# Output and last gate/up columns of a 96-token expert piece in lanes of 64, 32 and 32 tokens

### What does this kernel compute?

```python
D_MODEL, D_FF, N_EXPERTS, TOP_K = 1024, 2816, 8, 2

def moe_swiglu(h, w_router, wg, wu, wd):
    t = h.reshape(-1, h.shape[-1])                      # 384 x 1024
    logits = t @ w_router
    top_logit, top_e = lax.top_k(logits, TOP_K)
    gates = jax.nn.softmax(top_logit, axis=-1)
    ...                                                 # rows sorted by expert
    def expert_block(args):
        xb, e = args
        return (jax.nn.silu(xb @ wg[e]) * (xb @ wu[e])) @ wd[e]
    ...
    y = jnp.zeros_like(t).at[tok_sorted].add(out[dest] * gate_sorted[:, None])
    return y.reshape(h.shape)
```

### Which lines change?

A 96-token piece was computed at full width in `hidden_rest` and `output` (one matmul of 96 tokens for each 256 or 512 columns), and in `hidden` with three lanes of 32 tokens and 384 columns beside a fourth lane of 32 for the last 128 columns of all three token groups. Now `hidden` joins the first two lanes into one of 64 tokens; `hidden_rest` works in lanes of 64 and 32 tokens on 192 columns and a third one for the last 64 columns; and `output` does columns 0 to 767 in lanes of 64 and 32 tokens, and columns 768 to 1023 in the last 32 rows of the array. So the last quarter of each result row lies on partitions 96 to 127 of the result tile. The indirect write of whole rows stays as it was for the first piece, and when it has landed, three more indirect writes of 256 columns each put the last quarter in place, for every expert (rows out of bounds where the piece isn't 96 wide). Their row numbers take some more small VectorE operations ahead of the first expert.

```diff
-YWRITES = 5
+YWRITES = 7
...
@@ hidden
                 elif w == 96:
-                    parts = ([(32 * n, 0, 32 * n, 32, 0, 384) for n in range(3)]
+                    parts = ([(0, 0, 0, 64, 0, 384), (64, 0, 64, 32, 0, 384)]
                              + [(96, P * n, 32 * n, 32, 384, P) for n in range(3)])
...
@@ hidden_rest
-                    width = 128 * halves(w)
+                    if w == 64:
+                        parts = [(64 * n, 0, 0, 64, 128 * n, 128) for n in range(2)]
+                    elif w == 96:
+                        parts = ([(0, 0, 0, 64, 0, 192), (64, 0, 64, 32, 0, 192)]
+                                 + [(96, 64 * n, 32 * n, 32, 192, 64) for n in range(3)])
+                    else:
+                        parts = [(0, 0, 0, P, 0, 256)]
...
-                            for lane in range(2 // halves(w)):
-                                last = mm(bank[lane * w:(lane + 1) * w, at:at + width], xe[:, i, k, 0:w], wt[:, k, lane * width:(lane + 1) * width],
-                                          start=(k == 0), stop=(k == KT - 1))
-                                if k == 0 and lane == 0:
+                            for row, col, x0, rows_, c0, cn in parts:
+                                last = mm(bank[row:row + rows_, at + col:at + col + cn], xe[:, i, k, x0:x0 + rows_], wt[:, k, c0:c0 + cn],
+                                          start=(k == 0 and col == 0), stop=(k == KT - 1 and (row < 96 or col == P)))
+                                if k == 0 and row == 0:
                                     settle(last)
...
@@ turn_rest
-                        rows_ = w * 2 // halves(w)
+                        at = 256 * (i % 2)
+                        if w == 96:
+                            tp(bank[:, at:at + w], sgm[0:w, HC % 2, i, 0:P], ident[0:w, 0:w])
+                            tp(bank[0:64, at + w:at + 2 * w], sgm[0:w, HC % 2, i, P:P + 64], ident[0:w, 0:w])
+                            for m in range(3):
+                                last = mm(bank[64:P, at + w + 32 * m:at + w + 32 * m + 32], sgm[w:P, HC % 2, i, 64 * m:64 * m + 64], ident[w:P, w:P],
+                                          start=True, stop=True)
+                            continue
...
+            OUT_96 = [(0, 0, 0, 0, 64, 0, 512), (0, 64, 0, 64, 32, 0, 512), (0, 96, 0, 0, 32, 768, 256), (0, 96, 256, 32, 32, 768, 256),
+                      (1, 0, 0, 0, 64, 512, 256), (1, 64, 0, 64, 32, 512, 256), (1, 96, 0, 64, 32, 768, 256)]
+
+            def output_96(bank0, bank1, a, wt, f):
+
+                for b, row, col, at, rows_, c0, cn in OUT_96:
+                    bank, full = (bank0, bank1)[b]
+                    last = mm(bank[row:row + rows_, col:col + cn], a[:, at:at + rows_], wt[:, c0:c0 + cn],
+                              start=(f == 0 and col == 0), stop=(f == FT - 1 and (b == 1 or row < 96 or col > 0)))
+                    if f == 0 and (b, row) == (0, 0):
+                        settle(last)
+                    if f == FT - 1 and row == 96 and (b == 1 or col > 0):
+                        last.then_inc(full, 1)
+                return last
...
@@ output
+                            if w == 96:
+                                last = output_96(banks[i, 0], banks[i, 1], act_of(f, i, w), wt[:, f % 2, :], f)
+                                continue
...
@@ VectorE, ahead of the experts (corner_f becomes corner_i)
+            v.tensor_scalar(is96, vsum, 1.0, None, ALU.is_equal)
+            for n in range(3):
+                v.tensor_scalar(corner_no[:, 8 * n:8 * n + 8], cnt_at, lane_row[n], NOROW, ALU.is_le, ALU.mult)
+                last = v.tensor_scalar(corner_f[:, 8 * n:8 * n + 8], base_at, lane_row[n], 4.0, ALU.add, ALU.mult)
+            then(last)
+            v.scalar_tensor_tensor(is96, vsum, 3.0, is96, ALU.is_equal, ALU.add)
+            then(v.tensor_tensor(corner_f, corner_f, corner_no, ALU.add))
+            for n in range(3):
+                last = v.scalar_tensor_tensor(corner_f[:, 8 * n:8 * n + 8], is96, -NOROW, corner_f[:, 8 * n:8 * n + 8], ALU.mult, ALU.add)
+            then(last)
+            then(v.tensor_scalar(corner_f, corner_f, NOROW + 3.0, None, ALU.add))
+            v.tensor_copy(corner_i, corner_f)
...
@@ GpSimd
-                g_.indirect_dma_start(y_rows, at_row(30 + 8 * i + e), yt[:, i, :], None,
-                                      bounds_check=ROWS - 1, oob_is_err=False).then_inc(y_written, 16)
+                whole = g_.indirect_dma_start(y_rows, at_row(30 + 8 * i + e), yt[:, i, :], None, bounds_check=ROWS - 1, oob_is_err=False)
+                whole.then_inc(y_whole if i == 0 else y_written, 16)
...
+            def write_corner(e, n):
+                g_.indirect_dma_start(y_quarters, at_row(88 + 8 * n + e), yt[:, 0, 256 * n:256 * n + 256], None,
+                                      bounds_check=4 * ROWS - 1, oob_is_err=False).then_inc(y_written, 16)
...
-                for i in range(NPIECE):
+                for i in reversed(range(NPIECE)):
                     write_out(e, i)
+                pool.wait_ge(y_whole, 16 * (e + 1))
+                for n in range(3):
+                    write_corner(e, n)
```

More of the change, by code:

```diff
@@ L81, in constants @@
                            np.where(upper > 0, 0.0, NEG), np.where(lower > 0, 0.0, NEG), upper - eye]
-                          + tabs + [np.stack([(i % 32 == s) for s in range(2)] + [i, i % 64, i // 64], axis=1).astype(np.float32),
+                          + tabs + [np.stack([(i % 32 == s) for s in range(2)] + [i, i % 64, i // 64]
+                                      + [np.where(i < 96, 4096, 32 * n + i - 96) for n in range(3)], axis=1).astype(np.float32),
                              np.tile(8.0 ** np.arange(NE), (P, 1)).astype(np.float32)],
@@ L114, in hybrid_trunk @@
         row_of, row64_of, lane64_of = (CST[:, 7 * P + 130 + n:7 * P + 131 + n] for n in range(3))
-        pow8 = CST[:, 7 * P + 133:7 * P + 133 + NE]
+        lane_row = [CST[:, 7 * P + 133 + n:7 * P + 134 + n] for n in range(3)]
+        pow8 = CST[:, 7 * P + 136:7 * P + 136 + NE]
         tri = [upper, lower]
@@ L239, in hybrid_trunk @@
         packed = small[:, 712:713]
+        corner_f = small[:, 720:744]
+        corner_no = small[:, 744:768]
+        is96 = small[:, 516:524]
         idxu = sb("idxu", [P, NT, 8], U32)
-        idx = sb("idx", [P, 88], I32)
+        idx = sb("idx", [P, 112], I32)
         dest_i, row_i, yrow_i, half_i, out_i = idx[:, 0:6], idx[:, 6:30], idx[:, 30:54], idx[:, 54:70], idx[:, 70:79]
+        corner_i = idx[:, 88:112]
         order_i = idx[:, 80:88]
@@ L276, in hybrid_trunk @@
         early_loaded, late_loaded = sems("early0", "early1", "early2"), sems("late0", "late1", "late2")
-        y_filled, = sems("y_filled")
+        y_filled, y_whole = sems("y_filled", "y_whole")
         xrow_loaded = [sem(f"xrow_loaded{i}") for i in range(NPIECE)]
@@ L408, in hybrid_trunk @@
         y_halves = y_rows.rearrange("r (h d) -> (r h) d", h=2)
+        y_quarters = y_rows.rearrange("r (h d) -> (r h) d", h=4)
         block = ctx.enter_context(nc.Block())
@@ L975, in turn_rest @@
                         w = pieces[i][1]
-                        rows_ = w * 2 // halves(w)
+                        at = 256 * (i % 2)
[6 more added lines that the diff above has]
+                            continue
                         for m in range(halves(w)):
-                            at = 256 * (i % 2) + m * rows_
-                            last = tp(bank[:, at:at + rows_], sgm[0:rows_, HC % 2, i, m * P:(m + 1) * P], ident[0:rows_, 0:rows_])
+                            last = tp(bank[:, at + m * P:at + m * P + P], sgm[:, HC % 2, i, m * P:(m + 1) * P], ident)
                     last.then_inc(full, 1)
+            OUT_96 = [(0, 0, 0, 0, 64, 0, 512), (0, 64, 0, 64, 32, 0, 512), (0, 96, 0, 0, 32, 768, 256), (0, 96, 256, 32, 32, 768, 256),
[10 more added lines that the diff above has]
+                return last
             def output(e, pieces):
```

### Where does the old version spend its time?

The page is one execution under the profiler, slowest core; times in us unless marked ns, Lnnn a source line. Parts: engine busy times, 40 slices in busy tenths (PEclk is TensorE's granted clock), DMA queues, the critical chain, the costliest instruction groups (busy, mean ns, idle before and its releaser), DMA issues.

```text
span 2168.6 us, 27378 instructions
## 1 busy us (share of the span) xinstructions
PE 1995.4 (92%) x11623; PEld 1279.1 (59%) x11623; DVE 448.3 (21%) x1088; ACT 385.6 (18%) x819; POOL 127.0 (6%) x104
## 2 busy tenths in 40 slices
PE   5999987799999999987988999889989899999995
PEld 2554546786555578744586553548635356858582
DVE  2540126311000000137424100111002011111131
ACT  2221211302000000253312110211103121212120
POOL 0000123200000000000001000110010101010201
PEclk9999998899999999997897999999999999999998
DMA  9564420022654541211043556997569988989894
GB/s 330 212 221 155 155 68 30 1 78 85 210 171 155 181 163 64 96 63 48 1 154 144 197 193 208 323 384 245 214 209 382 357 299 285 354 285 352 295 362 161
DMA packets 232519, 427.68 MB, mean 197 GB/s; under 512 B 16030, under 2 KB 87165, under 8 KB 232062
## 3 DMA queue, kind: packets, MB, share of 16 engines
q1 hardware_dynamic: 219086, 412.50, 54.5%
q0 software_dynamic: 10208, 12.09, 1.6%
q10 hardware_dynamic: 3088, 1.06, 0.2%
HBM read 427.52 MB, written 25.85 MB: 209 GB/s over the span
## 4 chain that ended last, share of the span: by engine, by line
PE 69%; DVE 4%; DMA 3%; issue 2%; ACT 1%; another core or an unknown queue 1%; SPq 1%; POOL 0%; DVEq 0%; POOLq 0%; ACTq 0%
PE bank L908 22%; PE bank L1006 13%; PE bank L682 11%; PE bank L503 7%; PE bank L700 5%; PE bank L933 2%; DMA ring<-in_moe_w_gate_dram 2%; PE bank L441 1%; PE bank L473 1%; PE bank L772 1%; PE bank L747 1%; PE bank L771 1%; PE bank L736 1%; DMA ring<-in_moe_w_down_dram 1%
## 5 line engine op out<-in xcount | busy, mean ns | idle before, releaser
L908 PE MATMUL bank<-ring,HTXN 128*32 128x384 f32 (+3 forms) x4352 | 422.5, 400 | 39.3 <-issue 22.0
L908 PEld LDWEIGHTS bank<-ring,HTXN 128*32 128x32 f32 (+2 forms) x4352 | 295.8, 123 | 158.3 <-issue 128.6
L1081 ACT ACTIVATE arena<-bank 128x512 f32<-128x512 f32 (+2 forms) x328 | 152.4, 531 | 555.2 <-PE bank L1006 199.2
L1006 PE MATMUL bank<-ring,arena 128*96 128x512 f32 (+2 forms) x640 | 230.9, 602 | 5.5 <-DMA ring<-in_moe_w_down_dram 5.5
L682 PE MATMUL bank<-HTXN,ring 128*128 128x384 f32 x704 | 230.0, 487 | 2.7 <-DVE HTXN L1428 2.7
L503 PE MATMUL bank<-ring,HTXN 128*128 128x512 f32 (+4 forms) x624 | 199.4, 482 | 3.7 <-DVE HTXN L1428 2.7
L682 PEld LDWEIGHTS bank<-HTXN,ring 128*128 128x128 f32 x704 | 132.8, 190 | 93.9 <-issue 3.8
L1874 DVE TENSOR_TENSOR arena<-arena,bank 128x512 f32<-128x512 f32 x120 | 76.7, 684 | 511.9 <-PE bank L908 475.6
L503 PEld LDWEIGHTS bank<-ring,HTXN 128*128 128x128 f32 x624 | 115.7, 193 | 83.3 <-issue 74.1
L1006 PEld LDWEIGHTS bank<-ring,arena 128*96 128x96 f32 (+2 forms) x640 | 80.0, 158 | 138.8 <-issue 124.4
L1356 ACT ACTIVATE arena<-bank 128x512 f32<-128x512 f32 x120 | 65.2, 600 | 396.9 <-PE bank L908 386.3
(11 more groups left out here) (280 smaller groups left out, 1463.1 us busy)
## 6 DMA issues: line engine op xcount, KB each, us to landing
ring<-in_moe_w_gate_dram SPq DMA_DIRECT2D x64, 1024.0 KB, 6.8
ring<-in_moe_w_up_dram SPq DMA_DIRECT2D x64, 1024.0 KB, 6.3
ring<-in_moe_w_down_dram SPq DMA_DIRECT2D x64, 1024.0 KB, 7.4
ring<-in_w_mod_dram SPq DMA_DIRECT2D x24, 2048.0 KB, 12.4
arena<-in_moe_w_gate_dram SPq DMA_DIRECT2D x24, 1024.0 KB
arena<-in_moe_w_up_dram SPq DMA_DIRECT2D x24, 1024.0 KB
arena<-in_moe_w_down_dram SPq DMA_DIRECT2D x24, 1024.0 KB
ring<-in_w_in_dram SPq DMA_DIRECT2D x10, 2048.0 KB, 9.0
```

Source lines behind the costliest of these rows:

```text
L908: last = mm(bank[row:row + rows_, col:col + cn], xe[:, i, k, at:at + rows_], wt[:, c0:c0 + cn], start=(k == 0 and col == 0), stop=(k == KT ...
L1006: last = mm(out, act_of(f, i, w), wt[:, f % 2, 512 * h:512 * h + 512], start=(f == 0), stop=(f == FT - 1))
L1081: return act_fn(out, in_, ACT.Copy)
```

### What were the times without the change?

| what | value |
|---|---|
| time, median of 3 runs | 2173.86 us (2166.44 to 2175.99) |
| the profiled execution, its time | 2170.52 us |
| its span in the trace | 2168.6 us |
| TensorE matmul busy (PE) | 1995.4 us, 92% of the span |
| weight load (PEld) | 1279.1 us, 59% |
| VectorE (DVE) / ScalarE (ACT) | 448.3 us, 21% / 385.6 us, 18% |
| GpSimd (POOL) | 127.0 us, 6% |
| HBM read / written | 427.52 MB / 25.85 MB |
| share of the chain that ended last | PE 69%, DVE 4%, DMA 3%, issue 2% |
| of it, `hidden` (L908) / `output` (L1006) / `hidden_rest` (L933) | 22% / 13% / 2% |

### What was expected?

From 1177 us TensorE bounds the expert stages, except two experts with a single 64-token piece, bound by weight loading. Gains of 41 us less 10.5 us of costs: about 31 us faster, 2143 us, 8 in 10 between 2131 and 2160 us.

### Did it help?

The kernel now needs 20.1% more time.

The changed kernel takes 2607.04 us (median of 4 runs, 2605.65 to 2609.26) against 2173.16 us before (median of 4 runs; the experiments below have 7 runs of it, median 2173.84 us): ratio 1.2008, 95% interval 1.1988 to 1.2027. It is 433.9 us slower; the forecast was 31 us faster.

A forecast was written before the change was run, and what follows sets the result against it.

The forecast's parts named there:

- lanes of 32 run side by side: In existing gate/up work, 48 records of the 96-token form take 2.84 us against 3.60 us full-width: 0.79, ideal 0.75.
- 36 us of gain in the output: Output of the four 96-token pieces, 155.7 us before, would take 0.77 of its time, giving back 36 us.
- 5 us of gain in the last columns: Last gate/up columns of 96-token pieces, 28.6 us before, five short matmuls for one: perhaps 5 us gained.
- strongest rival: Unequal lanes don't overlap, output stays near 155.7 us, added work leaves about 2185 us; slower by over 0.5%: 0.05.
- smaller transposes: Cost set against the gains for smaller transposes: 1.5 us.
- tail writes: Second generation of writes behind the last expert, in series with a tail of 18.6 us: 5 us cost, an estimate.
- new waiting: New waits for weights, 3 us: a 96-token expert of about 98 us would need 34.6 MB at 353 GB/s.

### Why was the prediction wrong?

**The main cause.** A lane is a group of the array's columns that holds 32 or 64 tokens and takes its own weight columns. Lanes of 64 tokens and lanes of 32 tokens didn't run at the same time on TensorE, and each change from one width to the other cost about 0.13 us more. The kernel before had lanes of one width within a piece; the change put lanes of 64 and 32 tokens side by side in the three matmul phases of all four 96-token pieces. A gate/up step went from 0.664 to 1.569 us and an output step from 1.724 to 3.121 us. With the same columns and writes but all lanes 32 tokens wide the kernel takes 2156.67 us, with the mixed lanes 2607.04 us.

**The sum of the loss from these two terms.** A gate/up step has 384 columns in the wide lane, then 384 in the narrow ones: 2 x 0.65 us and two changes, where the four equal lanes took 0.664 us. An output step has 512 + 512 + 256 + 256 columns in turn and four changes, where one full-width pass took 1.724 us; with 0.86 us for 512 columns that is 2.58 + 0.53 = 3.11 us, measured 3.12. Over 320 gate/up steps, 64 steps of the last columns and 88 output steps there are 2 x 320 + 2 x 64 + 4 x 88 = 1120 changes, about 149 us; the lost overlap is the other two thirds.

**The step that failed: an overlap of 32-token lanes was taken for one of mixed lanes.** The forecast read that "lanes of 32 run side by side" from the existing gate/up work, with a ratio of 0.79, and let the new output work, a lane of 64 beside lanes of 32, take 0.77 of its time. The trace of before showed overlap within one width (lanes of 32, and in 64-token pieces lanes of 64), never across two. In the sum this turned 36 us of gain in the output into 123 us of loss, and 5 us of gain in the last columns into 31 us of loss.

**The joined lanes in the gate/up phase had no term at all.** The change also makes one lane of 64 tokens out of two of 32 there, and the forecast put that at nothing without giving a reason. That edit of one line is the largest loss: with it alone taken back the kernel took 2323.81 us, 283 us less.

**The way to the other side was named, but with the wrong reason, price and chance.** The forecast's strongest rival said that unequal lanes don't overlap and gave 2185 us, since it let the output stay at its old time; slower by over 0.5% had a chance of 0.05. Without overlap the 768 columns of the wide lane and the 768 of the narrow ones come one after the other, which is not as fast as one full-width pass of 1024 but slower (2.58 us a step without the changes of width, against 1.72), and the gate/up phase, which already ran in lanes, loses as well. The reason given was that a 32-wide lane holds up the 64-wide one in the in-order queue. With all lanes 32 wide, in the same order and still with one long matmul in some lanes beside two short ones in another, an output step takes 1.33 us; so the queue and uneven lanes are not what costs the time. The Trainium skill, TensorEngine Tiling (Array Packing), Key Properties, has a rule that bears on it: changing the tiling mode, not just the tile, drains TensorE. The runs agree, if the two widths are taken as two modes, and give the price: grouping the gate/up matmuls by width, with six changes fewer in four steps, saved 0.80 us.

**What held, and what was too small even so.** In the version with all lanes 32 wide the output step fell from 1.72 to 1.33 us, a ratio of 0.77 as forecast, 35 us in all against 36. The last columns gave nothing, where 5 us were forecast: most of their steps fell from 0.44 to 0.33 us, but pauses that no releaser explains took it back (31.65 us against 31.66 for the four pieces with a 64-token piece beside the first). The smaller transposes cost about 2.4 us (0.77 us a piece instead of 0.16) and not 1.5, the tail writes 1.5 us and not 5. The term that was mis-sized is the new waiting, put at 3 us: TensorE waits 11.4 us more for weights, as DMA is nearly always busy (0.97 in a stretch of one 96-token expert, 0.93 before), 17.4 us more with no releaser in the profile, of them 4.6 us in the last columns, and 9.8 us less for VectorE's product of gate and up; 19 us in all. Without counting the 4.6 us twice, 34.7 - 2.4 - 1.5 - 11.4 - 12.8 + 9.8 is 16 us, and the kernel is 17 us faster than before. So even without the mistake the change would have been worth about half of the 31 us.

**What stays open.** The gaps of about 5 us with no releaser stand at the first matmul of an expert, behind the branch into its code. In the kernel before they stood only at the first expert and behind the two experts with a single 64-token piece; with all lanes 32 wide they appear behind 96-token experts too. In the changed kernel, whose output is made of many short matmuls as well but takes 3.12 us a step, the gap behind a 96-token expert is 1.1 us. That the sequencer reaches the branch too late to hide its cost when the matmuls ahead of it are short and quickly done fits this, and could also be behind the pauses in the last columns; it was not tried. Nor was it tried why the two widths exclude each other; the runs show that they do, and what a change costs.

### What carries over to other kernels?

When a small matmul is packed into column lanes of TensorE, give all lanes that are meant to run together one width, even if that takes more matmuls and weight loads. Where widths must be mixed, order the work so that the width changes seldom, and count the lanes of each width as time of their own plus a price for each change (0.13 us here, with float32 and lanes of 64 and 32). An overlap read from a trace holds for the shapes in that trace: before adding it to a sum, check that the new shapes are among them. And give every edit a term in the sum, a small one too.

### What did the runs show of the hardware?

- 64-wide and 32-wide column lanes took turns: 13.8 us and 13.4 us busy in a stretch of 25.0 us, while two lanes of 32 start within 7 ns of each other, and two lanes of 64 with 256 columns each take 0.445 us where one full-width matmul takes 0.436 us.
- A change of lane width costs 0.133 us (6.27 against 5.47 us with six changes fewer); the sums of the gate/up and output steps agree with it.
- The number of matmuls and weight loads hardly counts here: an output step of nine matmuls in lanes of 32 takes 1.33 us for 768 columns, where full-width matmuls take 0.86 us for 512, which is 1.29 us for 768.
- Lanes with 192 columns still take half the time of 384: 0.325 to 0.335 us from step to step against 0.664. What the phase lost came in single pauses of 0.5 to 2.1 us without a releaser, 4.6 us in four pieces.
